# Spreading the eight scaled chunks of the coming norm over the eight evictions of the output projection

**Profile.** The page is one execution under the profiler, slowest core; times in us unless marked ns, Lnnn a source line. Parts: engine busy times, 40 slices in busy tenths (PEclk is TensorE's granted clock), DMA queues, the critical chain, the costliest instruction groups (busy, mean ns, idle before and its releaser), DMA issues.

```text
span 2100.3 us, 38161 instructions; the slowest of 8 cores (2092.1 to 2100.3 us)
## 1 busy us (share of the span) xinstructions
PE 1921.6 (91%) x11829; PEld 1072.8 (51%) x11829; DVE 1394.7 (66%) x2657; ACT 993.0 (47%) x1829; POOL 168.1 (8%) x154
## 2 busy tenths in 40 slices
PE   3688999999999999999996889989998999999999
PEld 1355555554555555555543455545556655555555
DVE  3565666656577868585883566566665859596775
ACT  3544544545344536363643445454442636364452
POOL 3120000101210000000111000000012100000000
PEclk9699999999999999999998899999999999999999
DMA  9932111121996111111676120111248950303111
GB/s 161 160 61 82 31 61 57 35 91 32 196 184 124 63 49 58 54 54 53 127 137 134 34 81 31 61 35 57 81 82 161 191 138 2 99 6 94 35 32 54
DMA packets 110529, 172.13 MB, mean 82 GB/s; under 512 B 11264, under 2 KB 81152, under 8 KB 110336
## 3 DMA queue, kind: packets, MB, share of 16 engines
q0 software_dynamic: 31856, 63.41, 18.7%
q1 hardware_dynamic: 77616, 105.86, 16.4%
q10 hardware_dynamic: 864, 0.43, 0.1%
HBM read 198.43 MB, written 34.64 MB: 111 GB/s over the span
## 4 chain that ended last, share of the span: by engine, by line
PE 75%; DVE 9%; issue 7%; ACT 5%; DMA 2%; DVEq 0%; SPq 0%; ACTq 0%; POOL 0%; POOLq 0%
PE ps L530 29%; PE ps L542 15%; PE ps L487 10%; PE ps L392 8%; PE ps L517 5%; PE ps L505 2%; PE ps L368 2%; ACT ex L743 2%; PE ps L465 1%; DVE th L1122 1%; PE ps L414 1%; DVE hM L983 1%; DMA xr<-xw 1%; PE ps L427 1%; DVE ro L1052 1%
## 5 line engine op out<-in xcount | busy, mean ns | idle before, releaser
L530 PE MATMUL ps<-hF,Wup 128*128 128x451 bf16 (+3 forms) x3520 | 650.3, 343 | 0.0
L1154 DVE SCALAR_TENSOR_TENSOR acc<-ps,vecs_s,acc 128x449 f32<-128x449 f32 (+3 forms) x880 | 531.3, 651 | 47.3 <-ACT acc L788 42.9
L788 ACT ACTIVATE acc<-ps,vecs_s 128x449 f32<-128x449 f32 (+3 forms) x440 | 308.5, 703 | 452.4 <-PE ps L530 447.4
L530 PEld LDWEIGHTS ps<-hF,Wup 128*128 128x128 bf16 x3520 | 343.1, 97 | 293.7
L487 PE MATMUL ps<-hM,Wgp 128*128 128x384 bf16 (+3 forms) x2304 | 381.7, 315 | 7.1 <-ACT th L778 7.1
L542 PE MATMUL ps<-gT,Wdn 128*128 128x449 bf16 (+3 forms) x1760 | 321.4, 344 | 0.0
L487 PEld LDWEIGHTS ps<-hM,Wgp 128*128 128x128 bf16 x2304 | 219.8, 98 | 131.2 <-issue 17.0
L542 PEld LDWEIGHTS ps<-gT,Wdn 128*128 128x128 bf16 x1760 | 171.9, 98 | 146.8 <-issue 3.1
L1122 DVE SCALAR_TENSOR_TENSOR th<-th,ps 128x384 f32<-128x384 f32 (+3 forms) x288 | 149.3, 518 | 141.1 <-PE ps L505 107.1
L778 ACT ACTIVATE th<-ps 128x384 f32<-128x384 f32 (+3 forms) x288 | 131.9, 464 | 198.2 <-PE ps L487 188.0
L1172 DVE TENSOR_TENSOR xf<-ps,xf 128x449 f32<-128x449 f32 (+3 forms) x80 | 46.9, 596 | 178.0 <-PE ps L542 156.9
(11 more groups left out here) (139 smaller groups left out, 1703.2 us busy)
## 6 DMA issues: line engine op xcount, KB each, us to landing
Wup<-wup POOLq DMA_DIRECT2D x44, 512.0 KB, 25.4
Wgp<-wgp POOLq DMA_DIRECT2D x16, 1024.0 KB, 24.7
x<-xr SPq DMA_DIRECT2D x72, 192.0 KB, 2.0
Wdn<-wdn POOLq DMA_DIRECT2D x16, 704.0 KB, 21.7
xr<-xw SPq DMA_DIRECT2D x40, 192.0 KB, 3.8
xna<-x SPq DMA_DIRECT2D x40, 192.0 KB, 3.9
xr<-x SPq DMA_DIRECT2D x40, 192.0 KB, 3.7
xn<-x SPq DMA_DIRECT2D x32, 225.5 KB, 4.2
```

The source lines that it names most:

```text
L530: i = t.matmul(ps[:, b, 0:w], lhsT=m.Wup[j][:, gv, kc, :], rhs=m.hF[:, kc, 0:w], start=(kc == 0), stop=(kc == 7))
L788: a.activation(out=m.acc[:, v % 3, gv, 0:w], in_=ps[:, (2 * v + gv) % 5, 2:2 + w], func=AF.Identity, scale=m.vecs[:, l, 62 + ch * 3 + 2:62 ...
L1154: v.scalar_tensor_tensor(out=acc, in0=ps[:, (2 * q + gv) % 5, k:k + w], scalar=m.vecs[:, l, 62 + ch * 3 + k:62 + ch * 3 + k + 1], in1=acc, ...
```

**Starting point.**

| what | value |
|---|---|
| time, median of 3 | 2097.83 us (2097.74 to 2098.78) |
| the profiled execution: its time | 2101.37 us |
| the profiled execution: span of its slowest core | 2100.3 us |
| spans of the 8 cores | 2092.1 to 2100.3 us |
| granted TensorE clock, by core | 0.973 to 0.976 |
| TensorE matmuls busy | 1921.6 us (91%) |
| VectorE busy | 1394.7 us (66%) |
| ScalarE busy | 993.0 us (47%) |
| shares of the chain that ended last | TensorE 75%, VectorE 9%, issue 7%, ScalarE 5%, DMA 2% |

**Computes.**

```python
def rms_norm(x, g):
    xf = x.astype(jnp.float32)
    y = xf * lax.rsqrt(jnp.mean(xf * xf, axis=-1, keepdims=True) + EPS)
    return (y * g.astype(jnp.float32)).astype(x.dtype)

for l in range(DEPTH):                       # DEPTH = 2, D_MODEL = 1024, SEQ = 8192, BATCH = 2
    h = rms_norm(x, norm1[l])
    z = h @ w_in[l]
    x_pool, q, k, v, u_s, v_s, gates = jnp.split(z, splits, axis=-1)
    ...                                      # y_a: causal pooling, y_b: window attention, y_c: spatial gating
    merged = g[:, :, 0] * y_a + g[:, :, 1] * y_b + g[:, :, 2] * y_c
    x = x + merged @ w_out[l]                # the output projection
    h = rms_norm(x, norm2[l])
    up = causal_dwconv(h @ w_up[l], conv_w[l], conv_b[l])
    gate, val = jnp.split(up, 2, axis=-1)
    x = x + (jax.nn.silu(gate) * val) @ w_down[l]
```

**Patch.** VectorE issues the same instructions in another order. Before, chunks 0 to 3 of the coming norm stood in front of the first eviction, and chunks 4 to 7 behind evictions 0 to 3. Now chunk `c` stands behind eviction `c`, for all 8. This concerns tiles 0 to 4 of each layer, ten output projections in all.

```diff
             for c in range(9):
                 ...
-            if tau + 2 <= NMT:
-
-                norm(n_mix(l, tau + 2), 0, 4)
             for c in range(8):
                 wout(l, tau, c)
-                if tau + 2 <= NMT and c < 4:
-                    norm(n_mix(l, tau + 2), 4 + c, 5 + c)
+                if tau + 2 <= NMT:
+
+                    norm(n_mix(l, tau + 2), c, c + 1)
```

**Estimate beforehand.** The prediction took TensorE to bound the kernel, its matmuls following one another except at named waits: 2097.8 - 20.2 (first-eviction waits) + 13.4 (block-projection waits) = 2091.0 us, with a range of 2086.5 to 2095.5 us.

**Effect.** Change in run time: -0.35%.

| | before | after |
|---|---|---|
| time, median of 20 | 2100.07 us | 2091.52 us |
| ratio to before, 95% interval | 1 | 0.9965 (0.9954 to 0.9975) |
| mean span of the 8 cores, profiled execution | 2095.2 us | 2085.9 us |
| TensorE waits for an eviction (L517 <- L1142), slowest core | 20.2 us, 11 times | none |
| TensorE waits for a scaled chunk at a block projection (L392 <- L983), slowest core | 16.2 us, 2 times | 28.0 us, 10 times |

The kernel is 0.35% faster, 5 to 10 us. The ratio leaves out the few executions in which the cores of one die ran at a lower clock; the medians hold them.

The account below looks back on a forecast made before the run.

Parts of the forecast that it names:

- VectorE's four chunks hold the third chunk of the projection: Output projection: four chunks scaled before the first eviction stop TensorE; nearly all of 20.2 us in 11 waits goes.
- The root: Output projection's start: the root comes at about the first eviction's time, so the norm chunk behind it hardly waits.
- an eviction and one scaled chunk fit into one chunk of TensorE: Output projection: an eviction and a scaled chunk take 1.0 us together, under the 1.38 us of TensorE's chunk.
- the wait moves to the block projection: Block projection, tiles 0 to 3 of both layers: TensorE waits for the eighth scaled chunk, 8 times 1.68 us, 13.4 us.
- the time to the last eviction's start: End of the output projection: 0.34 us of the 1.68 us wait, from 277.25 to 277.59.
- after tile 4: Output projection of tile 4: scaled chunks are needed only a tile later, so no wait is added and the gain is whole.
- The strongest way to a slower end: Block projection: VectorE reaches the eighth chunk late, 8 waits of 3.2 us, 2103 us; slower by over 0.2% given 0.06.

**Why the prediction was right.**

The forecast was 2091.0 us from 2097.8 us, 6.8 us faster; the ratio of 0.9965 on 2100 us is 7.4 us faster.

The main cause: TensorE stood still in the output projection because four scaled chunks ran on VectorE in front of the first eviction, and this wait of 20.2 us is gone, while a smaller one of 11.8 us was made at the block projection, TensorE's next work, where the eighth scaled chunk now comes last. Taking the first part alone (nothing in front, but the eighth chunk behind the sixth eviction) made the kernel 1.2% faster, 2075.5 us; taking the second alone (four in front, the other four behind the last four evictions) made it 0.84% slower, 2117.0 us. The two ratios, 0.9879 and 1.0084, add up to -0.0121 + 0.0084 = -0.0037, and the change as made measured -0.0035; their intervals of 0.0025 and 0.0017 either way are far wider than this agreement, which is in part chance.

- *That VectorE's four chunks hold the third chunk of the projection, and nearly all of the 20.2 us goes.* Right: not one wait for an eviction is listed any more. The Trainium skill, Perfetto Trace Analysis, section Optimization Strategy, says that a gap that repeats on the engine that should be saturated can mean too little room in SBUF or PSUM for the next tile; here a gap of 1.98 us repeated from projection to projection and went away while the two PSUM banks stayed the same, so it was the order of work on the releasing engine. The root, which ScalarE delivers at about the time of the first eviction, holds nothing up (in tile 1 of the first layer it ended at 258.67, and the first chunk that needs it started at 259.08). The term was a little small: in tile 4 of the first layer the wait of 1.98 us cost 2.14 us, and ten projections had a wait there, of 0.75 to 2.92 us.
- *That an eviction and one scaled chunk fit into one chunk of TensorE.* Right: the pairs take 1.08 us from the eviction's start to the scaled chunk's end, and follow each other every 1.3 us, as TensorE's chunks end.
- *That the wait moves to the block projection, 8 times 1.68 us, 13.4 us.* Right in place and number, too large in size: 8 waits of 1.4 to 1.5 us, 11.8 us. The term that was mis-sized is the time to the last eviction's start. It had been read as 0.34 us from the start of the next stage, which before began while the projection's last matmuls still ran; from the end of the last matmuls it is 0.18 us (267.85 to 268.03). With 0.47, 0.61 and 0.25 us behind it the sum is the 1.51 us measured.
- *That after tile 4, whose scaled chunks are needed only a tile later, the gain is whole.* Right: the two projections of tile 4 became 2.1 and 2.8 us shorter on the mean of the cores, the second with the help of the clock, which had been at 0.88 on three cores. Those of tiles 1 to 3 became 1.3 us shorter in sum, since 1.98 us (less in the second layer) was traded for 1.4 to 1.5 us; one of them, tile 3 of the second layer, got 0.6 us longer, as its wait had been only 0.75 us. With the new order in tiles 0 and 4 alone the kernel took 2094.3 us, 0.9970 of before.
- *Not in the sum: the clock.* In tile 0 of the first layer the projection became 3.0 us shorter, though its waits fell by only 1.7 us (3.06 to 1.39 us on the slowest core). Before, TensorE's granted clock fell to 0.50, the lower level, for 2.9 us right behind the wait of 2.87 us; now it stays at 1.00. The Trainium skill, Perfetto Trace Analysis, section Matmul Optimizations, says that "The matmul engine dynamically scales power based on utilization, so it's important that matmuls execute back-to-back in batches"; this tile agrees, with its 0.50 after the wait and 1.00 without it. But the gain was lost again elsewhere. Over all stages of the two traces, mean of the cores, the projections give 12.1 us, the bodies of the tiles (what lies between the projections) and the feed-forward parts take 2.4 us and the start 0.3 us, which leaves the 9.4 us between the mean spans. The mean granted clock over the whole span is 0.975 before and 0.975 after. So it did no harm that the sum left the clock out, and that was luck: nothing in it said that as many falls would be added as were taken away.

The traces show where they stand. Outside the start of each layer (up to 165 us, and 1020 to 1185 us) the granted clock fell to the lower level 47 times before and 46 times after, over the 8 cores and up to TensorE's last matmul. Behind the waits for an eviction it fell 17 times before and never after. In the bodies it fell 23 times before and 42 times after, each time within 1.2 us of the end of one wait, of 0.5 to 0.6 us for ScalarE's exponentials, the last of a group of short ones; this wait stands nine times on each core, in both kernels. The other falls, 7 and 4, came behind waits for the merged branches. The number is no constant: with the early start alone it was 36, with the late end alone 61. The body behind tile 3 of the second layer is one such place: it took 66.4 us on seven of eight cores before and 67.8 to 68.0 us on all of them after. On the slowest core its clock was 1.00 before; after, it fell to 0.68 in a stretch in which TensorE was busy all the time, right behind that wait of 0.61 us:

```profile
1540.00:1545.00 5.00, 5.00 (x36) 3.06 (x35) 2.51 (x7) 1.22 (x4) 0.00 (x0) 0.68 0.93 309
```

The new wait of 1.38 us ahead of this body is not what makes the difference: with the early start alone there is no such wait, and five of eight cores took 68.0 us; with the late end alone it is there, and all eight took 66.4 us. Why the clock falls behind this wait on one core and not on another stays open.

The strongest way to a slower end, waits of over 3 us at the block projection, didn't come: the longest of the new ones was 1.51 us.

**What to carry to other kernels.**

When an in-order engine both frees the buffers of the engine that sets the time and prepares work for a later stage, look at both ends of that stage. Side work ahead of the first release was a wait of the bounding engine here, and so was side work behind the last release where the next stage needed it at once; in the middle it was nearly free. Moving all of it to the middle was worth 1.2%, while freeing the start at the price of the end kept 0.35%. Ask for each stage what comes right behind it: after tile 4, where the prepared data wasn't needed at once, the same order cost nothing at the end.

**What the runs showed of the hardware.**

Equal waits did not cost equal time. With four chunks in front and the last four behind the last evictions, the same two waits of 1.98 and 1.51 us made one projection 14.7 us long at a granted clock of 1.00 and the next one 16.2 us at 0.89. Without the change, tile 0 of the second layer took 10.7 us on two cores at 1.00 and 12.3 to 12.4 us on six at 0.86, with a wait of 2.92 us on both kinds. In the kernel before, the clock fell behind 14 of the 16 waits of 2.9 us for an eviction and behind 3 of the 40 of 1.98 us; with the late end alone, behind 19 of the 40 of 1.98 us; in the kernel after, behind none of its 64 new waits of 1.4 to 1.5 us. It also fell behind waits of 0.5 to 0.6 us that close a group of short ones, 23 times of 72 before and 42 of 72 after. So a sum of waits alone gave 12 us where the late end cost 17.6 us.
